# The last block's latent inputs made on GpSimd, and four changes of order

**Trace summary.** How to read it: one execution, slowest core, us unless ns; L and a number is a source line. 1 busy time by engine, 2 the same in 40 slices (tenths; PEclk the granted TensorE clock), 3 DMA queues, 4 the chain that set the end, 5 groups by cost and what they waited for, 6 DMA issues and landing times.

```text
span 2091.0 us, 30437 instructions; the slowest of 8 cores (2079.5 to 2091.0 us)
## 1 busy us (share of the span) xinstructions
PE 1934.8 (93%) x10606; PEld 930.5 (44%) x10799; DVE 858.8 (41%) x1323; ACT 790.2 (38%) x1185; POOL 420.2 (20%) x506
## 2 busy tenths in 40 slices
PE   2999999979899999999999999988999789999997
PEld 1444444434344444444444444434555433444446
DVE  1222225636345322236521123665777574221157
ACT  1223113442667211115521113475777485111135
POOL 1110025695000100035200004500000000000244
PEclk9999999999999999999999999998999999999999
DMA  9976643820204655632442330236777750422202
GB/s 181 190 122 112 113 84 67 143 40 1 51 9 72 102 92 90 109 75 35 78 71 41 56 56 1 48 66 122 130 134 132 132 92 12 85 49 47 42 36 87
DMA packets 162546, 167.41 MB, mean 80 GB/s; under 512 B 126360, under 2 KB 128988, under 8 KB 162144
## 3 DMA queue, kind: packets, MB, share of 16 engines
q0 software_dynamic: 31280, 119.24, 33.6%
q1 hardware_dynamic: 131120, 46.23, 10.6%
HBM read 245.79 MB, written 8.26 MB: 121 GB/s over the span
## 4 chain that ended last, share of the span: by engine, by line
PE 73%; ACT 9%; issue 6%; DMA 6%; DVE 5%; SPq 1%; POOL 0%; DVEq 0%; ACTq 0%; POOLq 0%
PE ps L666 37%; PE ps L680 21%; PE ps L816 4%; DMA big<-w 2%; ACT big L1394 2%; ACT big L559 2%; DMA big<-w_ada 1%; PE ps L795 1%; DVE big L539 1%; PE ps L829 1%; PE ps L367 1%; DVE big L542 1%; DMA big<-big 1%; PE ps L1367 1%; DMA big<-xT 1%
## 5 line engine op out<-in xcount | busy, mean ns | idle before, releaser
L666 PE MATMUL ps<-big 128*128 128x512 bf16 x4132 | 914.4, 380 | 22.5 <-ACT big L706 12.8
L666 PEld LDWEIGHTS ps<-big 128*128 128x128 bf16 x4224 | 411.2, 98 | 516.9 <-issue 32.4
L725 DVE TENSOR_TENSOR big<-ps,big 128x512 bf16<-128x512 f32 x264 | 182.3, 692 | 706.4 <-PE ps L666 625.2
L680 PE MATMUL ps<-big 128*128 128x512 bf16 (+1 forms) x2243 | 456.8, 362 | 2.4
L706 ACT ACTIVATE big<-ps 128x512 f32<-128x512 f32 x264 | 156.9, 595 | 646.1 <-PE ps L666 646.1
L680 PEld LDWEIGHTS ps<-big 128*128 128x128 bf16 x2288 | 223.0, 98 | 230.5
L650 POOL DMA_DIRECT2D big<-w x88 | 47.5, 548 | 845.0 <-PE ps L666 314.2
L597 DVE SCALAR_TENSOR_TENSOR big<-ps,big 128x512 f32<-128x512 f32 (+1 forms) x152 | 109.7, 722 | 260.0 <-PE ps L680 209.8
L542 DVE TENSOR_TENSOR big<-big 128x512 f32<-128x512 f32 (+1 forms) x164 | 150.0, 915 | 30.0 <-ACT big L526 12.8
L557 ACT ACTIVATE big<-big 128x512 bf16<-128x512 f32 x120 | 97.5, 812 | 134.3 <-DVE big L542 134.3
L480 POOL TENSOR_TENSOR big<-big 128x512 f32<-128x512 f32 (+1 forms) x78 | 103.3, 1324 | 179.3 <-DVE big L597 178.7
(11 more groups left out here) (135 smaller groups left out, 1390.8 us busy)
## 6 DMA issues: line engine op xcount, KB each, us to landing
big<-w POOLq DMA_DIRECT2D x88, 512.0 KB, 7.2
big<-w_ada POOLq DMA_DIRECT2D x72, 512.0 KB, 8.5
big<-w POOLq DMA_DIRECT2D x32, 704.0 KB, 7.1
big<-xT SPq DMA_DIRECT2D x6, 1024.0 KB, 16.7
yT<-big SPq DMA_DIRECT2D x16, 256.0 KB, 2.0
big<-cp_w_in POOLq DMA_DIRECT2D x6, 512.0 KB, 13.3
big<-cp_w_out POOLq DMA_DIRECT2D x4, 512.0 KB, 17.3
big<-w_o POOLq DMA_DIRECT2D x4, 512.0 KB, 10.6
```

The costliest lines, as they stand in the source:

```text
L666: o = e.matmul(self.ps[b[m]], lhsT=self.WJ[j % NSLOT][:, m, k, :], rhs=self.H[:, k, sl], start=k == 0, stop=k == KC - 1)
L680: o = e.matmul(self.ps[b][:, 0:w], lhsT=self.WC[c][:, j, :], rhs=self.G[:, min(tb, 2), j, t0:t0 + w], start=j == 0, stop=j == NJ - 1)
L725: e.tensor_tensor(out=self.G[:, tb, j, :], in0=self.ps[self.bank[('up', f, j, tb, 1)]], in1=self.TA[self.ta[('up', f, j, tb)]], op=ALU.mul ...
```

**Timings so far.**

- median of 3 runs: 2087.54 us (2085.19 to 2090.07)
- profiled execution, device time: 2092.6 us
- its span, slowest core: 2091.0 us
- spans of the 8 cores: 2079.5 to 2091.0 us
- TensorE busy: 1934.8 us (93%)
- VectorE busy: 858.8 us (41%)
- ScalarE busy: 790.2 us (38%)
- GpSimd busy: 420.2 us (20%)
- chain that ended last: TensorE 73%, ScalarE 9%, issue 6%, DMA 6%, VectorE 5%

**Computes.**

```python
xp = ffn_sub(xp, ...)                 # sub 0: SwiGLU, half step
hp = modulate(xp, mp[3], mp[4])
yp = conv_pool_mixer(hp, ...)         # sub 1: even layer
yp = mla_attend(...) @ mla_w_o[j]     # sub 4: odd layer, latents from hp @ w_dq, hp @ w_dkv
xp = layer_norm(ALPHA * xp + mp[5] * yp, ln_g[i, 1], ln_b[i, 1])
xp = ffn_sub(xp, ...)                 # subs 2 and 5; sub 3 opens the odd layer

def ffn_sub(x, shift, scale, gate, g, b, w1, w3, w2):
    h = modulate(x, shift, scale)
    return layer_norm(ALPHA * x + 0.5 * gate * swiglu(h, w1, w3, w2), g, b)

def conv_pool_mixer(x, ...):          # u, gate, hp = split(x @ w_in)
    a = conv_module(u, gate, ...)     # u * sigmoid(gate), 31-tap depthwise conv, layer norm, SiLU
    b = pool_module(hp, ...)          # window means of 2, 4, 8, 16 minus hp, times pool_w
    return jnp.concatenate([a, b], -1) @ w_out
```

**Patch.** GpSimd makes H of the latents' last block (sub 4, tb 2) from the normed chunks of sub 3, by one multiply-and-add per chunk; ScalarE makes only X there. In the plans, ScalarE's output of a chunk comes one step after VectorE has normed it, at the start of the last three feed-forwards (LATER), in the mixer (GATED, where ScalarE's deviation also comes one step later) and in the latents (LATENT). In the mixer only the edges of the pooling tiles are zeroed, ahead of the gated units; the pooling tiles change places, so that PA no longer shares memory with the norm's tiles and PB does. At the program's start the loads of `w13` from slot 1 on are issued only once TensorE has used the fifth `w_ada` tile. At the end of attention, three groups of the output projection run between the last three value groups.

```diff
@@ -203,8 +203,8 @@
         self.DG = self.view(go, (4, 31 * 128), BF16)
         self.CB = self.view(go + 31744, (4, 6, 286), BF16)
-        self.PB = self.view(go + 45472, (6, 271), F32)
-        self.PA = [self.view(go + 51976 + 6504 * i, (6, 271), F32) for i in range(2)]
+        self.PA = [self.view(go + 45472 + 6504 * i, (6, 271), F32) for i in range(2)]
+        self.PB = self.view(go + 58480, (6, 271), F32)
         self.CO = [self.view(o, (4, TB), F32) for o in (wo + 4 * 4096, go + 45472)]
         self.DT = self.view(wo, (4, T), BF16)
         self.PW = self.view(wo + 6 * 4096, (4, 128), BF16)
@@ -434,6 +435,8 @@
     def h_ready(self, sub, c, tb):
         if sub == 0:
             return (self.mod_d if c % 2 else self.mod_a).at((c, tb))
+        if sub == 4 and tb == 2:
+            return self.ln_input.at(c)
         return self.ln_out.at((sub - 1, tb, c))
@@ -534,8 +537,12 @@
         t = self.ln_tile(sub, tb, c)
         if c >= 3:
             e.wait_ge(*self.ln_out.at((sub, tb, c - 3)))
+            if (sub, tb) == (3, 2):
+                e.wait_ge(*self.ln_input.at(c - 3))
         elif self.ln_before:
             e.wait_ge(*self.ln_out.at(self.ln_before))
+            if self.ln_before == (3, 2, 7):
+                e.wait_ge(*self.ln_input.at(7))
         e.tensor_tensor(out=t, in0=src, in1=self.MEAN[:, 0:w], op=ALU.subtract).then_inc(*self.ln_cent.up((sub, tb, c)))
         e.wait_ge(*self.ln_rstd.at((sub, tb)))
         e.wait_ge(*self.ln_cent.at((sub, tb, c)))
@@ -554,19 +561,33 @@
                          bias=self.vcol(CO_LNB + 40 + c)).then_inc(*self.ln_out.up((sub, tb, c)))
             return
         r = 1 if tb < 2 else 0
-        e.activation(out=self.H[:, c, sl], in_=t, func=AF.Identity, scale=self.FV[:, 2 * sub + 2, r, c:c + 1],
-                     bias=self.FV[:, 2 * sub + 3, r, c:c + 1])
+        if (sub, tb) != (3, 2):
+            e.activation(out=self.H[:, c, sl], in_=t, func=AF.Identity, scale=self.FV[:, 2 * sub + 2, r, c:c + 1],
+                         bias=self.FV[:, 2 * sub + 3, r, c:c + 1])
         e.activation(out=self.X[:, c, sl], in_=t, func=AF.Identity, scale=self.VAX[:, 0, sub * 8 + c:sub * 8 + c + 1],
                      bias=self.VAX[:, 1, sub * 8 + c:sub * 8 + c + 1]).then_inc(*self.ln_out.up((sub, tb, c)))
+    def pool_ln_input(self, e):
+
+        for c in range(KC):
+            e.wait_ge(*self.ln_norm.at((3, 2, c)))
+            e.tensor_scalar(out=self.H[:, c, tokens(3, 2)], in0=self.ln_tile(3, 2, c), scalar1=self.FV[:, 8, 0, c:c + 1],
+                            scalar2=self.FV[:, 9, 0, c:c + 1], op0=ALU.mult, op1=ALU.add).then_inc(*self.ln_input.up(c))
+
     EIGHT = [(), (0, 1), (2,), (3,), (4,), (5,), (6,), (7,)]
-    NINE = [(), (0,), (1,), (2,), (3,), (4,), (5,), (6,), (7,)]
-
-    TEN = [None, (), (0,), (1,), (2,), (3,), (4,), (5,), (6,), (7,)]
+
+    LATER = [None, (), (0,), (1,), (2,), (3,), (4,), (5,), (6,), (7,)]
+    LATER_ACT = [None, (), None, (0,), (1,), (2,), (3,), (4,), (5,), (6,), (7,)]
+
+    GATED = [None, None, (0,), (1,), (2,), (3,), (4, 5), (6,), (7,)]
+    GATED_ACT = [None, (), None, (0,), (1,), (2,), (3,), (4, 5), (6,), (7,)]
+
+    LATENT = [None, (0,), (1,), (2,), (3,), (4,), (5,), (6,), (7,)]
+    LATENT_ACT = [(), None, (0,), (1,), (2,), (3,), (4,), (5,), (6,), (7,)]
     FIVE = [(), (0, 1), (2, 3), (4, 5), (6, 7)]
@@ -574,14 +595,14 @@
         if n == 0:
             self.dve_ln_var(e, sub, tb)
         elif n < len(plan):
-            for c in plan[n]:
+            for c in plan[n] or ():
                 self.dve_ln_norm(e, sub, tb, c)
     def act_ln_part(self, e, sub, tb, n, plan):
         if n == plan.index(()):
             self.act_ln_std(e, sub, tb)
-        elif n and n < len(plan):
-            for c in plan[n]:
+        elif n < len(plan):
+            for c in plan[n] or ():
                 self.act_ln_out(e, sub, tb, c)
@@ -604,6 +625,8 @@
             for pair in ADA_START:
                 self.pool_ada(e, pair)
             for j in range(NSLOT):
+                if j == 1:
+                    e.wait_ge(*self.filled.at(('ada', 4)))
                 if j == JB0:
                     e.wait_ge(*self.x_in[3].at(0))
                 if j == JB0 + 2:
@@ -705,7 +728,7 @@
             e.wait_ge(*self.filled.at(('up', f, j, tb, 0)))
             e.activation(out=self.TA[i], in_=self.ps[self.bank[('up', f, j, tb, 0)]], func=AF.Silu).then_inc(*self.silu.up((f, j, tb)))
             if f:
-                self.act_ln_part(e, sub - 1, 2, n, self.TEN)
+                self.act_ln_part(e, sub - 1, 2, n, self.LATER_ACT)
             elif n in (JB0 - 2, 2 * JB0 - 2):
                 self.act_modulate_x(e, 1 if n < JB0 else 2)
             elif n >= 20 and n % 3 == 0 and n < 44:
@@ -725,7 +748,7 @@
             e.tensor_tensor(out=self.G[:, tb, j, :], in0=self.ps[self.bank[('up', f, j, tb, 1)]],
                             in1=self.TA[self.ta[('up', f, j, tb)]], op=ALU.mult).then_inc(*self.glu.up((f, j, tb)))
             if f:
-                self.dve_ln_part(e, sub - 1, 2, n, self.TEN)
+                self.dve_ln_part(e, sub - 1, 2, n, self.LATER)
             elif n in (JB0 - 2, 2 * JB0 - 2):
                 self.dve_modulate_x(e, 1 if n < JB0 else 2)
             if (f, n) in ADA_UP:
@@ -902,10 +925,11 @@
     def act_mixer(self, e):
         for n, (i, tb) in enumerate(self.UG):
             self.act_gate(e, i, tb)
-            self.act_ln_part(e, 0, 2, n, self.EIGHT)
+            self.act_ln_part(e, 0, 2, n, self.GATED_ACT)
         e.wait_ge(*self.pa_zero.at(0))
-        for gi, tb in self.HP:
+        for n, (gi, tb) in enumerate(self.HP):
             self.act_hp(e, gi, tb)
+            self.act_ln_part(e, 0, 2, 8 + n, self.GATED_ACT)
         for i, tb in self.UG_LAST:
             self.act_gate(e, i, tb)
         for gi, tb in self.HP_LAST:
@@ -983,14 +1007,14 @@
         e.wait_ge(*self.acc_sq.at((0, 2, KC - 2)))
         e.memset(self.CB[:, :, :, 0:15], 0.0)
         e.memset(self.CB[:, :, :, 271:286], 0.0).then_inc(*self.cb_zero.up(0))
+        for i in range(2):
+            e.memset(self.PA[i][:, :, 0:8], 0.0)
+            o = e.memset(self.PA[i][:, :, 264:271], 0.0)
+        o.then_inc(*self.pa_zero.up(0))
         for n, (i, tb) in enumerate(self.UG):
             self.dve_cglu(e, i, tb)
-            self.dve_ln_part(e, 0, 2, n, self.EIGHT)
-
-        e.wait_ge(*self.ln_out.at((0, 2, 7)))
-        for i in range(2):
-            o = e.memset(self.PA[i], 0.0)
-        o.then_inc(*self.pa_zero.up(0))
+            self.dve_ln_part(e, 0, 2, n, self.GATED)
+        self.dve_ln_part(e, 0, 2, 8, self.GATED)
         for i, tb in self.UG_LAST:
             self.dve_cglu(e, i, tb)
         e.wait_ge(*self.cb_zero.at(0))
@@ -999,6 +1023,8 @@
             e.tensor_scalar_mul(out=self.CB[:, i, 1:4, 0:15], in0=self.CB[:, i, 0:3, 256:271], scalar1=flag).then_inc(*self.cb_halo.up((i, 0)))
             e.tensor_scalar_mul(out=self.CB[:, i, 0:3, 271:286], in0=self.CB[:, i, 1:4, 15:30], scalar1=flag).then_inc(*self.cb_halo.up((i, 1)))
         self.dve_fused(e, 2)
+
+        e.wait_ge(*self.ln_out.at((0, 2, 7)))
         for gi in range(4):
             self.dve_pooling(e, gi)
         self.dve_ln_var(e, 'conv', 0)
@@ -1058,6 +1084,7 @@
             e.dma_start(out=self.KRb[64:68, 1536:2048], in_=self.dr['maskk'][:, 1024:1536]).then_inc(*self.mask_in[1].up(0, 16))
     def pool_mla(self, e):
+        self.pool_ln_input(e)
         e.wait_ge(*self.krb_done.at(2))
         for i in range(4):
             e.dma_start(out=self.QR[i][64:68, 0:1024], in_=self.dr['onehot']).then_inc(*self.onehot_in[i].up(0, 16))
@@ -1138,7 +1165,7 @@
             if n == 0:
                 e.wait_ge(*self.filled.at(('ssq', 3, 2, 7)))
             e.activation(out=self.XB[c], in_=src, func=AF.Square).then_inc(*self.lat_sq.up((tb, kind, c)))
-            self.act_ln_part(e, 3, 2, n, self.NINE)
+            self.act_ln_part(e, 3, 2, n, self.LATENT_ACT)
             if kind == 'k' and c == 0:
                 self.act_mla_rms(e, tb, 'q')
             if kind == 'k' and c == 1:
@@ -1156,7 +1183,7 @@
     def dve_mla_latents(self, e):
         for n in range(9):
-            self.dve_ln_part(e, 3, 2, n, self.NINE)
+            self.dve_ln_part(e, 3, 2, n, self.LATENT)
             if n in (3, 4):
                 self.dve_ckv_raw(e, 0, n - 3)
         for tb in range(NTB):
@@ -1354,21 +1381,35 @@
             if g < 72:
                 for kind, x, nh in self.ahead(h, i)[1:]:
                     self.pe_ahead(e, kind, x, nh, 7)
+            else:
+
+                if g == 72:
+                    self.banks.next = 0
+                    e.wait_ge(*self.exp_done.at(70))
+                self.pe_attn_out(e, g - 72, 0)
         for n, (c, tb) in enumerate(GROUPS):
-            w = self.WM[7 + c // 2]
-            b, was = self.banks.take(('y', 4, c, tb), self.resid, (4, c, tb))
-            if n >= 5:
-                e.wait_ge(*was)
```

(31 more changed lines are left out.)

**After the run.** The kernel now needs 0.82% less time.

The changed kernel took 2069.5 us against 2086.4 us (medians); the ratio is 0.9918, with a 95% interval of 0.9899 to 0.9938. That is some 17 us, 0.8%, faster, where 2058 us was forecast. The profiled execution's span was 2069.6 us on its slowest core.

What follows compares the result with a forecast made beforehand. TensorE, busy 93% of the span, was taken to set the end, its idle time beside the last block's four norms being winnable. 15 + 8 + 4 + 2.5 = 29.5 us gave 2058 us, 2048 to 2071 in 8 of 10 cases.

Steps and rivals of the forecast that it cites:

- the start of the last three feed-forwards: Starts of the feed-forwards: TensorE's waits for SiLU are 12.8 us in all, some of them stay; 8 us won.
- the mixer: Mixer: later outputs and early, small zeroing remove 12 us of waits and some 3.5 us of slow clock; 15 us won.
- The latents: Latents: ScalarE loses eight outputs of 0.8 us, but VectorE's order holds part of the path; 4 us won.
- Attention's end: End of attention: a 1.73 us group fits into the 3.71 us wait, but statistics then wait for the residual; 2.5 us.
- The start: Program start: gains nothing; the second and third blocks go on when x lands, which the weights' order hardly moves.
- the held-back weights starve TensorE: Part of the slower case, near 2095 us: TensorE starved at the start by over 20 us; chance of slower 0.03.

**Why the prediction was right in its sign and near the edge of its range.**

**The main cause of the measured outcome is the start of the last three feed-forwards.** ScalarE's outputs of a normed chunk, made one step after VectorE's norm, no longer make ScalarE wait for VectorE and TensorE for ScalarE. With that plan alone the kernel took 0.9922 of the time before (0.9905 to 0.9939); with the whole change it took 0.9918. The forecast had the mechanism and only 8 us for it; the three stages became 15.7 us shorter, 4.3 to 5.9 us each. Two things were mis-sized. TensorE's waits for SiLU before the change were 19, of 12.8 us in all. The forecast set some of that aside for the deviation with its two table loads and for the first feed-forward, but none of the 19 lay in the first feed-forward or beside the table loads, and all 19 went. And a listed wait understates its cost: in the timeline of the kernel before,

```profile
1036.06 3.61 PE L666 MATMUL ps<-big 128*128 128x512 bf16 x16 [0.57 <-ACT big L706]
1040.35 3.61 PE L666 MATMUL ps<-big 128*128 128x512 bf16 x16 [0.67 <-ACT big L706]
1044.64 3.61 PE L666 MATMUL ps<-big 128*128 128x512 bf16 x15 [0.67 <-ACT big L706]
```

the units follow each other at 4.29 us with a wait of 0.67 us, where 16 matmuls in a row, at 0.216 us each, take 3.45 us: the stop cost 0.84 us. The listed wait starts at the modelled end of the last matmul, 0.38 us after its start and so 0.16 us later than the next one could have started. 19 stops of 0.84 us are 16 us, about what was won. The 4.29 us are the time of a loop that VectorE and ScalarE go round once a unit, each waiting for the other:

```profile
1036.02 0.69 DVE L725 TENSOR_TENSOR big<-ps,big 128x512 bf16<-128x512 f32 x1 [2.20 <-ACT big L706]
...
1038.20 0.82 ACT L557 ACTIVATE big<-big 128x512 bf16<-128x512 f32 x1 [2.28 <-DVE big L542]
```

In the changed kernel this start is one row of TensorE without a stop, and ScalarE waits for TensorE instead:

```profile
1008.70 31.68 PE L689 MATMUL ps<-big 128*128 128x512 bf16 x143
...
1034.86 0.60 ACT L729 ACTIVATE big<-ps 128x512 f32<-128x512 f32 x1 [1.40 <-PE ps L689]
```

**The step that failed is the mixer.** The forecast was 15 us won there, with the 124 diagonal tiles that GpSimd makes for the convolution, "0.64 us each", ending "near 491 us, just ahead of the fourth convolution, which would need them near 494". The first half held: the waits for the gated product and the pooled eviction went, and the first stage became 16.9 us shorter. But the diagonals ended at 504.4 us and TensorE was there at 490.2 us, so it waited 14.2 us and then lost 2.8 us at a low clock: the stage of the convolution became 17.3 us longer, and the win was gone. Without the fourth group's diagonals that stage fell from 74.1 to 56.8 us; with the mixer's order alone put into the kernel before, the time did not change (0.9991, 0.9978 to 1.0004).

The 0.64 us came from a row of 110 diagonals that lay almost wholly ahead of VectorE's pooling. The last 14 took 19 us, since the whole group of 124 took 89.1 us in the kernel before, a number that the same profile held: 411.6 + 89.1 is 500.7 us, already behind the 494. The diagonals that slow down are single ones: a diagonal takes 0.58 us, but beside each of the pooling's VectorE instructions of some 1.8 us one takes 1.84 to 2.3 us. On each of the eight cores, before and after the change, there are as many long diagonals as such instructions among them: 5 to 11 before (9 in the profile shown) and all 14 after, since the reordering brought the pooling from 68 us to 52 us behind the first diagonal. Each costs some 1.3 us, so five more account for some 6 of the 7 us by which the group grew (96.0 in place of 89.1). With five sixths of the pooling left out there were none, the 124 diagonals took 76.6 us and TensorE did not wait. So the engine off the critical path was not only near its limit; the change itself made it slower.

The Trainium skill, "SBUF — State Buffer", section "Who interferes with whom", says that a VectorE instruction with two inputs from SBUF contends with a GpSimd instruction that reads SBUF, and that the pair of ports they share is an exclusive lock. The full-length pooling agrees: its instructions of 1.8 us read both inputs from SBUF, and each holds up one diagonal for about its whole length. The shortened pooling doesn't show it: beside additions with two inputs from SBUF of 0.44 to 0.55 us no diagonal took longer than alone.

**The latents, forecast 4 us faster, became 2.2 us slower.** The forecast saw that ScalarE has eight outputs fewer but not what the plan does beside that: X comes one step later, X is what gives the norm's tile back, and there are three tiles. VectorE's last norm waits for X of the fifth chunk, which ScalarE now makes after TensorE's second unit of the next block. VectorE's waits in the changed kernel:

```profile
1370.72 0.69 DVE L546 TENSOR_TENSOR big<-big 128x512 f32<-128x512 f32 x1 [3.69 <-ACT big L567]
...
1373.70 0.69 DVE L546 TENSOR_TENSOR big<-big 128x512 f32<-128x512 f32 x1 [1.49 <-ACT big L567]
```

Behind it in VectorE's order stands the rotary key that TensorE waits for: 4.8 us where it was 1.8. With X put back one step, and GpSimd still making H, the stage took 48.0 us. GpSimd's part of the change was not at fault, but no gain of it is shown either: that stage and the one behind it took 63.8 us together, against 63.6 to 64.2 us where ScalarE makes H.

**Attention's end came out about as forecast**: 2.5 us was forecast, 2.6 us measured. No run tried it alone; the stage took 294.5 to 294.8 us in the four kernels with the new end and 296.1 to 297.1 us in the three without it. The groups of the output projection fill part of the waits of the last value groups, and TensorE then stands 2.3 us before the first statistics, as the timeline of the changed kernel shows (L1410 the projection, L507 the statistics):

```profile
1647.22 0.85 PE L1361 MATMUL ps<-big 128*128 128x129 bf16 x12 [1.83 <-DMA big<-big]
1647.91 1.89 PE L1410 MATMUL ps<-big 128*128 128x512 bf16 x8
...
1654.24 0.38 PE L507 MATMUL ps<-big 128*128 128x512 bf16 x1 [2.27 <-ACT big L451]
```

**The start was right**: nothing was forecast. The changed kernel reached the mixer at 404.2 us, 1.8 us earlier than the kernel before, but three other kernels with the new start reached it at 406.6 to 407.6 us, and three with the old one at 406.0 to 407.1 us. No gain is shown, and no sign that the held-back weights starve TensorE there.

The sum: 15.7 us in the feed-forwards and 2.6 us at attention's end, less 2.2 us in the latents, with the mixer at nothing, is 16 us, where 29.5 us were forecast. That the time still lies inside the range, 1.5 us from its upper edge, is in part luck: 15 us missing in the mixer and 6 us in the latents were set against nearly 8 us more than forecast in the feed-forwards, which have nothing to do with them.

**What to carry to other kernels.**

Before a stage is shortened, find for each input of the next stage when it is ready, and take that from the total of its group or from its last instruction, not from the rate of its first ones: the 17 us won in the mixer only brought TensorE sooner to GpSimd's tiles. Where two engines that evict banks in program order also feed each other, see whether their loop takes longer than a unit's matmuls; here one step of distance between them was worth 4.3 to 5.9 us at each feed-forward. But count the buffers when a step is moved: where a later step also gives a tile back, the same distance cost 2 us in the latents.

**What the runs showed of the hardware.**

GpSimd's multiply of a bf16 tile of 128x128 from SBUF took 0.58 us from one start to the next by itself. While VectorE worked on f32 instructions of some 1.8 us with both inputs in SBUF, one such multiply took 1.84 us or more for each of them, 14 for 14 in the changed kernel, so that the average beside the pooling rose to 1.26 and 1.39 us; beside such instructions of 0.44 to 0.55 us it stayed at 0.58 us. VectorE's own additions were not slower for it: three in a row took 5.61 us beside the diagonals (changed kernel) and 5.61 us after their end (kernel before). GpSimd counts as busy all the time, so a profile's busy share doesn't show it; the count per window does, and the spread of the durations. In the other direction, beside GpSimd's making of H in the latents single norm steps of VectorE took 1.08 us in place of 0.69 us.
